# Moving sums, PSUM banks and a first softmax in the order of an eight-core Conformer layer

## The diff under test

It makes four moves in the order of work; no arithmetic changes.

- Of the sums of weight blocks of group 2, which VectorE makes between the 8 accumulations of group 0, the third to fifth go from behind accumulations 2, 3 and 4 (counted from 0) to behind accumulations 6 and 7.
- In group 1 ScalarE does the Silu of the gate ahead of the rounding of the next weight pieces, not behind it.
- The memory keys go to PSUM banks 4 to 7, the memory values to 2 and 3, the totals for the norm to 0 and 1, and the waits of those that use the banks next change with them.
- Scores, maxima, exponentials and normalisation of softmax item 0 go from the first pass of the loop to a place ahead of the last of the four value units.

```diff
             def total():
...
                 for half in range(2):
-                    b = bank(4 + half)[:, 0:HN]
+                    b = bank(half)[:, 0:HN]
...
-                pe.wait_ge(acc_done, KT * (GROUPS - 1) + 6 + t // 2 + 1)
+                pe.wait_ge(acc_done, KT * (GROUPS - 1) + 4 + t // 2 + 1)
                 for k in range(KT):
-                    mm = step(bank(t)[:, 0:MEM], weight(u, k * P, P), both(mem_hi, mem_lo, ALL, k), k == 0, k == KT - 1)
+                    mm = step(bank(4 + t)[:, 0:MEM], weight(u, k * P, P), both(mem_hi, mem_lo, ALL, k), k == 0, k == KT - 1)
...
-                        mm = step(bank(6 + m), both(mem_hi, mem_lo, ALL, k, slice(m * P, (m + 1) * P)),
+                        mm = step(bank(2 + m), both(mem_hi, mem_lo, ALL, k, slice(m * P, (m + 1) * P)),
                                   weight(u, i * BANK, BANK), k == 0, k == KT - 1)
...
             for t in range(CT):
 
-                pe.wait_ge(mk_out, t + 1)
+                if t >= 2:
+                    pe.wait_ge(mv_out, t - 1)
...
                     for c in range(2):
+                        pe.wait_ge(mk_out, c + 1)
                         for i in range(4):
...
             def turn_queries(src, b, n):
                 pe.wait_ge(q_out, n + 1)
-                pe.wait_ge(mv_out, n + 1)
+                pe.wait_ge(mk_out, n + 3)
...
             def scores(n):
                 if n == 0:
-                    pe.wait_ge(v_out, 1)
+                    pe.wait_ge(k_out, PAIRS)
...
             pe.wait_ge(qt_out, 2)
             for j in range(4):
+                if j == 3:
+                    scores(0)
                 u = U_V + j
                 lo_wait(pe, u)
...
             for n in range(ITEMS + 1):
-                if n < ITEMS:
+                if 0 < n < ITEMS:
                     scores(n)
...
             def deviation():
                 act.wait_ge(total_done, 2)
-                nc.scalar.activation(split(std[:]), halves(4), ACT.Sqrt, bias=eps[:],
+                nc.scalar.activation(split(std[:]), halves(0), ACT.Sqrt, bias=eps[:],
...
             for kind, g, i in STEPS:
+                if kind == "up" and g == 1 and i >= UPS - 2:
+                    gate_silu(g, UPS - 1 - i)
                 round_pieces(step_piece(kind, g, i) + F_CUT)
...
-                    if i >= UPS - 2:
+                    if g > 1 and i >= UPS - 2:
                         gate_silu(g, UPS - 1 - i)
...
-                copy(mk[:, t, :], bank(t)[:, 0:MEM], mk_out)
+                copy(mk[:, t, :], bank(4 + t)[:, 0:MEM], mk_out)
...
-                copy(mv[m][:], bank(6 + m), mv_out)
+                copy(mv[m][:], bank(2 + m), mv_out)
...
-            load_table(ACT.Exp)
-            after(U_V + 3)
-            split_hi(U_GATE + 2 + CUT)
...
+            load_table(ACT.Exp)
+            exps(0)
+            after(U_V + 3)
+            split_hi(U_GATE + 2 + CUT)
...
             for n in range(ITEMS + 1):
-                if n < ITEMS:
+                if 0 < n < ITEMS:
                     exps(n)
...
-                        make_sums(piece_up(2, (2, 2, 5, 7, 9, 9, 9, 9)[i]))
+                        make_sums(piece_up(2, (2, 2, 2, 2, 2, 2, 5, 9)[i]))
...
-            dve.wait_ge(ct_hi_done, 1)
-            cut(ct_lo[:], ct[:], ct_hi[:], ct_lo_done)
-
-
-            split_lo(U_GATE + 2)
-            dve.wait_ge(w_used, U_V + 4)
...
+            maxima(0)
+            split_lo(U_GATE + 1)
+            dve.wait_ge(ct_hi_done, 1)
+            cut(ct_lo[:], ct[:], ct_hi[:], ct_lo_done)
+
+
+            split_lo(U_GATE + 2)
+            normalise_probs(0)
+            dve.wait_ge(w_used, U_V + 4)
...
             for n in range(ITEMS + 1):
-                if n < ITEMS:
+                if 0 < n < ITEMS:
                     maxima(n)
...
-                if n < ITEMS:
+                if 0 < n < ITEMS:
                     normalise_probs(n)
```

More of the change, by code:

```diff
@@ L900, in _, with scores @@
                     turn_queries(mq_tok, 7, 1)
+            def scores(n):
+                if n == 0:
+                    pe.wait_ge(k_out, PAIRS)
+                elif n <= MEM_ITEMS:
+                    pe.wait_ge(exp_done, n)
+                else:
+                    pe.wait_ge(max_done, n)
+                if n < MEM_ITEMS:
+                    for e in range(2):
+                        h = 2 * n + e
+                        mm = nc.tensor.matmul(bank(3)[:, e * MEM:(e + 1) * MEM], mqt[:, h, :], mk[:, h, :],
+                                              start=True, stop=True)
+                else:
+                    h = n - MEM_ITEMS
+                    r, t = slice(DH * (h % 2), DH * (h % 2 + 1)), h // 2
+                    for i in range(2):
+                        mm = nc.tensor.matmul(bank(3 + i)[:, 0:HN], qt[r, t, :], keys[r, t, i * HN:(i + 1) * HN],
+                                              start=True, stop=True)
+                mm.then_inc(qk_done, 1)
             pe.wait_ge(qt_out, 2)
             for j in range(4):
+                if j == 3:
+                    scores(0)
                 u = U_V + j
@@ L944, in _ @@
             gate(1)
-            def scores(n):
-                if n == 0:
-                    pe.wait_ge(v_out, 1)
[L950 to L965, removed]
             def turn_probs(n):
@@ L1874, in normalise_probs @@
                 i.then_inc(norm_done, 1)
+            maxima(0)
[5 more added lines that the diff above has]
+            dve.wait_ge(w_used, U_V + 4)
+            for r in range(LT):
+                if r == 2:
+                    split_lo(U_GATE + CUT)
+                nc.vector.tensor_copy(vals[:, r, :], bank(V_BANK[r])).then_inc(v_out, 1)
             def cut_out(m):
```

## What the kernel has to compute

```python
x = x + 0.5 * swiglu_ffn(rms_norm(x, ffn1_norm), w_up1, w_down1)
h = rms_norm(x, mix_norm)
u_conv, qkv, mq, g_logits = split(h @ w_in)
y_conv = conv_module(u_conv, ...)            # GLU, depthwise conv of 31 taps, LayerNorm, swish, projection
y_att = chunked_attention(q, k, v, ...)      # 8 heads, band of 576 keys, relative bias
y_mem = memory_attention(mq, rms_norm(mem, mem_norm), mem_w_kv, mem_w_o)   # 4 heads, 256 memory tokens
gates = sigmoid(g_logits + b_gate)           # one gate a branch
x = x + (gates[0] * y_conv + gates[1] * y_att + gates[2] * y_mem) @ w_out
x = x + 0.5 * swiglu_ffn(rms_norm(x, ffn2_norm), w_up2, w_down2)
return rms_norm(x, final_norm)
```

## Where the time went without the edit

| | before |
|---|---|
| time, median of 3 runs (lowest, highest) | 773.6 us (773.15, 774.09) |
| the profiled execution: its own time, span | 772.43 us, 770.6 us |
| spans of the 8 cores | 769.2 to 770.6 us |
| TensorE matmul busy | 751.6 us (98%) |
| VectorE busy | 644.7 us (84%) |
| ScalarE busy | 403.7 us (52%) |
| GpSimd busy | 319.0 us (41%) |
| the chain that ended last | TensorE 75%, VectorE 15%, issue 4%, ScalarE 4%, DMA 1% |

### Profiler output for the unedited kernel

The page is one execution under the profiler, slowest core; times in us unless marked ns, Lnnn a source line. Parts: engine busy times, 40 slices in busy tenths (PEclk is TensorE's granted clock), DMA queues, the critical chain, the costliest instruction groups (busy, mean ns, idle before and its releaser), DMA issues.

```text
span 770.6 us, 11912 instructions; the slowest of 8 cores (769.2 to 770.6 us)
## 1 busy us (share of the span) xinstructions
PE 751.6 (98%) x4426; PEld 684.8 (89%) x4426; DVE 644.7 (84%) x892; ACT 403.7 (52%) x637; POOL 319.0 (41%) x220
## 2 busy tenths in 40 slices
PE   7999899999999999999999999999999998899996
PEld 5789899999999999999999998999877776688885
DVE  4889779998989898989896689699468889999996
ACT  3543463444443434343434355552356677887885
POOL 0347887968686868686868500100001200000000
PEclk9999999999999999999999999999999999999999
DMA  8257040404040404040403394792049899899991
GB/s 270 89 187 220 4 137 29 146 20 141 24 137 28 138 28 137 28 137 30 137 28 126 88 290 143 251 324 88 27 149 293 290 295 289 265 317 324 324 329 40
DMA packets 41697, 122.29 MB, mean 159 GB/s; under 512 B 3880, under 2 KB 4008, under 8 KB 41384
## 3 DMA queue, kind: packets, MB, share of 16 engines
q1 hardware_dynamic: 38304, 111.95, 45.4%
q10 hardware_dynamic: 3336, 9.59, 3.9%
HBM read 121.00 MB, written 3.15 MB: 161 GB/s over the span
## 4 chain that ended last, share of the span: by engine, by line
PE 75%; DVE 15%; issue 4%; ACT 4%; DMA 1%; POOL 0%; SPq 0%; ACTq 0%; DVEq 0%
PE ps L662 23%; PE ps L664 23%; PE ps L663 23%; DVE w_lo L485 6%; PE ps L848 2%; PE ps L718 2%; ACT w_hi L1135 2%; DMA x<-x_in 1%; DVE x L1716 1%; DVE sums_a L1594 1%; DVE s_lo L543 1%; DVE probs L1862 1%; DVE row_sums L1609 1%; ACT probs L1408 0%; POOL f_lo L549 0%
## 5 line engine op out<-in xcount | busy, mean ns | idle before, releaser
L662 PE MATMUL ps<-s_hi,f_hi 128*128 128x320 f32 x560 | 173.8, 310 | 2.1 <-DVE x L1716 2.1
L663 PE MATMUL ps<-s_lo,f_hi 128*128 128x320 f32 x560 | 173.4, 310 | 0.0
L664 PE MATMUL ps<-s_hi,f_lo 128*128 128x320 f32 x560 | 173.3, 309 | 0.0
L549 POOL TENSOR_TENSOR f_lo<-w_raw,f_hi 128x512 fp32r<-128x512 f32 x84 | 122.6, 1471 | 25.0 <-ACT f_hi L1144 25.0
L662 PE MATMUL ps<-hid_hi,f_hi 128*128 128x320 f32 x352 | 109.5, 311 | 0.3 <-DVE x L1716 0.2
L664 PE MATMUL ps<-hid_hi,f_lo 128*128 128x320 f32 x352 | 108.6, 309 | 0.0
L663 PE MATMUL ps<-hid_lo,f_hi 128*128 128x320 f32 x352 | 108.6, 309 | 0.0
L662 PEld LDWEIGHTS ps<-s_hi,f_hi 128*128 128x128 f32 x560 | 105.7, 189 | 2.5 <-DVE x L1716 2.4
L663 PEld LDWEIGHTS ps<-s_lo,f_hi 128*128 128x128 f32 x560 | 105.7, 189 | 0.1
L664 PEld LDWEIGHTS ps<-s_hi,f_lo 128*128 128x128 f32 x560 | 105.7, 189 | 0.0
L485 DVE TENSOR_TENSOR w_lo<-w_raw,w_hi 128x1024 fp32r<-128x1024 f32 x80 | 97.9, 1245 | 5.2 <-ACT w_hi L1135 3.9
(11 more groups left out here) (224 smaller groups left out, 1546.7 us busy)
## 6 DMA issues: line engine op xcount, KB each, us to landing
w_raw<-weights SPq DMA_DIRECT2D x153, 512.0 KB, 5.7
w_wide<-weights SPq DMA_DIRECT2D x54, 512.0 KB, 7.5
x<-x_in SPq DMA_DIRECT2D x8, 320.0 KB, 8.3
bias_rows<-rel_ext ACTq DMA_DIRECT2D x1, 2560.0 KB
bias<-bias_rows ACTq DMA_DIRECT2D x8, 320.0 KB, 6.3
gates<-b_gate ACTq DMA_DIRECT2D x1, 1536.0 KB, 10.5
mem_tok<-mem_in ACTq DMA_DIRECT2D x1, 1024.0 KB, 5.0
w_raw<-weights SPq DMA_DIRECT2D x2, 256.0 KB, 6.5
```

The lines of the kernel that those rows point to most:

```text
L549: nc.gpsimd.tensor_tensor(f_lo[:, f_slot(p), :], whole_piece(p)[0], f_hi[:, f_slot(p), :].bitcast(F32), ALU.subtract).then_inc(f_lo_done, 1)
L662: nc.tensor.matmul(dst, sh, mh, start=start, stop=False)
L663: nc.tensor.matmul(dst, sh, ml, start=False, stop=False)
L664: return nc.tensor.matmul(dst, sl, mh, start=False, stop=stop)
```

## Forecast, written ahead of the run

TensorE was taken to set the pace wherever its operands are ready, with gains at three places where they are not. 2.5 + 1 + 2 = 5.5 us off 773.6 gave 768.1 us, range 764.8 to 771.6.

## On the chip

New time over old: 0.9945, so faster.

| | before | changed |
|---|---|---|
| time, median | 773.66 us (773.15 to 774.09) | 769.74 us (lowest 768.66) |
| ratio, 95% interval | | 0.9945 [0.9931, 0.9959] |
| the profiled execution: its own time, span | 772.43 us, 770.6 us | 769.5 us, 767.7 us |
| spans of the 8 cores | 769.2 to 770.6 us | 765.0 to 767.7 us |

The ratio stands for 4.25 us (3.2 to 5.3 us); its comparison leaves out one execution of 785.53 us, in which two cores ran at a mean clock of 0.96 and were 15 us or more behind the rest.

What follows compares the result with a forecast made beforehand.

Steps and rivals of the forecast that it cites:

- its three terms: Savings at the down-products of group 0 (2.5 us), the memory keys (1 us) and the first memory item's softmax (2 us).
- The down-products of group 0: 75 to 90 us: accumulations no longer wait behind three VectorE sums; 2.5 of 3.2 us lost are won and kept.
- lost products: 75 to 90 us should hold 102 products and holds 80: about 3.2 us, part of it in a clock of 0.94.
- waits for hidden products: Group 0's down-products: some such waiting stays, so only 2.5 of the 3.2 us are taken as gain.
- The forecast of the other side: Later sums delay group 2's pieces, earlier exponentials the gates' weight pieces; gains given back, more sums on path: 776 us; slower 0.05.
- The memory keys: First key product needs accumulations of rows 4 and 5, not the last two; row totals move forward about as much: 1 us.
- The other half of that fear: Gates: ScalarE's earlier exponentials make their weight pieces late, so gains are given back; part of the 776 us case, slower 0.05.
- The early softmax: First memory item's softmax, 2.5 us of VectorE's chain, goes under the last value unit; gates 2 and 3 remain: 2 us.
- The low clock that the forecast named in this stretch: Around the first memory item's softmax: TensorE issues only 29 products in 10 us at a clock of 0.83.
- the sum of the forecast: Whole kernel: 2.5 + 1 + 2 = 5.5 us off 773.6, giving 768.1 us; faster 0.88.

## Looking back

### Why the sum held and two of its three terms did not

The change made the kernel 4.25 us faster (3.2 to 5.3 us), and the main cause is one move: three sums of weight blocks no longer stand between the accumulations that free TensorE's PSUM banks in group 0. With that move and the earlier Silu alone the kernel took 770.0 us against 774.17, a ratio of 0.9947, where the whole change has 0.9945; with the sums alone it took 770.8 us, a ratio of 0.9953.

**The down-products of group 0: forecast 2.5 us, brought 2.7 us and, on some cores, 1.45 us more.** Before, VectorE made three sums between the accumulations (core 5: start us, us, engine, line, operation, tiles):

```profile
81.32 1.85 DVE L1594 TENSOR_TENSOR sums_a<-w_raw 128x512 f32<-128x512 f32 x1
83.10 0.81 DVE L1716 SCALAR_TENSOR_TENSOR x<-ps,x 128x640 f32<-128x640 f32 x1
83.83 1.33 DVE L1594 TENSOR_TENSOR sums_a<-w_raw 128x512 f32<-128x512 f32 x1
85.08 0.81 DVE L1716 SCALAR_TENSOR_TENSOR x<-ps,x 128x640 f32<-128x640 f32 x1
85.82 1.05 DVE L1594 TENSOR_TENSOR sums_b<-w_raw 128x512 f32<-128x512 f32 x1
```

With the change accumulations follow each other (core 1), until VectorE waits for TensorE and not TensorE for it:

```profile
79.50 3.00 DVE L1723 SCALAR_TENSOR_TENSOR x<-ps,x 128x640 f32<-128x640 f32 x4
83.38 0.83 DVE L1723 SCALAR_TENSOR_TENSOR x<-ps,x 128x640 f32<-128x640 f32 x1 [0.88 <-PE ps L664]
...
85.88 0.99 DVE L1601 TENSOR_TENSOR sums_a<-w_raw 128x512 f32<-128x512 f32 x1
```

The forecast counted 3.2 us of lost products and left some of it to waits for hidden products. Those waits did not stay: TensorE's idle time of 2.3 us there went to 0.2 us with the sums alone and, on seven of the eight cores, to nothing with the Silu moved too. What the forecast undersized is the clock, of which it took a part at most. On two cores of the profile of before the products go slower after the idle time; here core 5, TensorE (start us, us, engine, line, operation, tiles):

```profile
85.67 0.31 PE L662 MATMUL ps<-hid_hi,f_hi 128*128 128x320 f32 x1
85.81 0.31 PE L663 MATMUL ps<-hid_lo,f_hi 128*128 128x320 f32 x1
85.96 0.31 PE L664 MATMUL ps<-hid_hi,f_lo 128*128 128x320 f32 x1
88.39 0.64 PE L662 MATMUL ps<-s_hi,f_hi 128*128 128x320 f32 x1 [2.12 <-DVE x L1716]
88.82 0.47 PE L663 MATMUL ps<-s_lo,f_hi 128*128 128x320 f32 x1
89.09 0.47 PE L664 MATMUL ps<-s_hi,f_lo 128*128 128x320 f32 x1
89.36 0.47 PE L662 MATMUL ps<-s_hi,f_hi 128*128 128x320 f32 x1
```

Products of 320 columns start every 0.146 us up to the idle time, and every 0.267 us behind it: 320 / 0.267 us is 1.2 GHz, the lower level. The stretches of core 4 show how far the granted clock fell (the third column from the end):

```profile
75.00:90.00 15.00, 12.67 (x84) 12.14 (x84) 14.28 (x18) 5.23 (x9) 11.83 (x8) 0.99 0.17 60
90.00:105.00 15.00, 15.00 (x94) 15.00 (x94) 6.81 (x13) 9.43 (x19) 9.53 (x7) 0.89 0.19 49
105.00:120.00 15.00, 15.00 (x104) 15.00 (x103) 13.99 (x18) 7.90 (x13) 13.76 (x8) 1.00 0.50 164
```

From group 2's first product to the last accumulation of group 10, cores 4 and 5 took 367.5 us and the six others 366.1, so the drop cost 1.45 us. The time is that of the slowest core, so one core that drops can be enough; 2.7 + 1.45 = 4.15 us is near the 4.1 us that the two moves measured. That the two add up in this way is argued and not shown: in this very execution core 3, which kept its clock, spans 770.4 us and core 5, which didn't, 770.6. The other executions speak for it. In 13 others of the kernel before, the slowest core always had a mean granted clock (over the whole span, so any drop counts) of 0.994 to 0.997 and spanned 772.0 us (median), while cores at 0.999 spanned 769.0; in six with the two moves it is 768.2 against 766.9. So cores that kept their clock gained 2.1 us, and the slowest 3.8. In the profiles the drop was there on two cores of eight in the kernel before, on six in the kernel before without mask additions, and on none of the 32 cores of the four profiles with the sums moved. The Trainium skill's page "TensorE: Matmul & The Clock Gate", section "What's actually happening", says that the clock is set by how busy TensorE has lately been; the traces agree as far as the drop follows the 2.1 us of idle time and goes with it. Why the other cores, with the same idle time, kept their clock isn't settled.

**The forecast of the other side did not come about.** It was feared that sums made later would hold up the weight pieces of group 2. With the change TensorE is busy for 29.84 to 29.92 of the 30 us from 90 to 120 us, with 203 to 205 products (at the pace of 0.146 us there would be 205), so the pieces are in time but for 0.1 to 0.2 us. The other half of that fear, a gain given back in the gates' loop, did come about, by another cause that is told below.

**The memory keys: forecast 1 us, brought 0.1 us.** The step that failed is that the row totals would move forward with the first key product. The totals wait for the squares of the last accumulation, and so does all behind them. Core 5 before:

```profile
455.43 0.36 PE L662 MATMUL ps<-mem_hi,w_hi 128*128 128x256 f32 x1 [0.62 <-DVE x L1716]
...
456.67 1.75 DVE L1553 TENSOR_TENSOR sq_sum<-sq_sum,sq 128x640 f32<-128x640 f32 x2
...
458.47 1.34 PE L702 MATMUL ps<-sq_sum,ones 128*128 128x320 f32 x4
```

and core 1 with the change:

```profile
451.41 0.28 PE L662 MATMUL ps<-mem_hi,w_hi 128*128 128x256 f32 x1
...
453.42 1.74 DVE L1560 TENSOR_TENSOR sq_sum<-sq_sum,sq 128x640 f32<-128x640 f32 x2
...
455.22 1.34 PE L702 MATMUL ps<-sq_sum,ones 128*128 128x320 f32 x4 [0.85 <-DVE sq_sum L1560]
```

The key products start 3.81 us ahead of the totals instead of 3.04, with no wait for an accumulation; but in both kernels the totals follow the end of the squares' addition within 0.1 us, and now TensorE idles 0.85 us ahead of them. The wait was moved. The kernel with the sums and the Silu moved, which keeps the old banks, takes the same 23.3 us from the last accumulation to the convolution as the changed one, so nothing of the 0.1 us is sure to be the banks'. The move wasn't run by itself.

**The early softmax: forecast 2 us, brought 1.6 us by the loop's start and 0.3 us at the end.** The step that failed is to take a gain at the entry of a loop for a gain at its exit. The maxima of the second memory item came 1.63 us nearer to the value units. The low clock that the forecast named in this stretch (0.83) cost nothing up to the loop: it was there on three of the eight cores, and all eight took 23.8 us from the value units' turn to head 0's maxima. Then the loop from head 0's to head 7's maxima took 42.97 us instead of 41.6. In it GpSimd adds a mask to each bias after its load, and these additions fell worse: on three cores the maxima waited 1.2 us for one of them, and weight pieces beside others took 3.6 us instead of 2.36. With the additions left out in both kernels the loop takes 38.1 us in both and the early softmax keeps 1.67 us to the end. How much of the give-back is the later landing of a bias load beside the weight stream and how much the collision itself is open: leaving the addition out takes away both.

The Trainium skill's page "SBUF — State Buffer", section "Who interferes with whom", says that a VectorE instruction with two inputs in SBUF contends with a GpSimd instruction that reads SBUF, and one with at most one SBUF input doesn't, unless it is in a mode that uses both of VectorE's ports, as a `tensor_scalar` can be. The trace agrees: the weight pieces (two SBUF inputs) go from 2.36 to 3.56 us for two, while the maxima (PSUM and SBUF) keep 0.82 us beside an addition (core 0 at 601.83 us). The normalisation, a `tensor_scalar` on one SBUF input, took 1.92 us beside an addition (core 0 at 608.90 us) and 0.55 us otherwise.

That the sum of the forecast, 5.5 us, is near the measured 4.25 us is in part luck, since the errors ran against each other: the clock's 1.45 us were left out, and 2.6 us (0.9 of the keys, 1.7 of the softmax) were counted too much.

### What to carry to other kernels

Ahead of the work that frees a buffer for the bottleneck engine, no other work should stand in the list of the engine that frees it, even if that engine is only 84% busy: here three sums of 1.0 to 1.8 us each cost TensorE 2.3 us and some cores their clock. A gain at one point counts only when it is known what else ends at the next meeting point: where two waits end at the same place (here keys and squares) and one is moved, the other takes over. Ahead of a loop paced by one engine's list, look for the pieces of other engines that share something with it, since their places decide what the loop keeps.

### What the runs showed of the hardware

An idle time of 2.1 us on TensorE was followed on some cores, and not on others with the same idle time, by products at 1.2 instead of 2.4 GHz, at a cost of 1.45 us. Six GpSimd additions of 128x640 elements, 1.5 to 2.7 us each, made a loop 3.5 to 4.9 us longer (38.1 us without them, 41.6 and 42.97 us with them), though GpSimd had 0% of the chain of before; without them 2.0 us of that were lost again behind the loop, so that at the end of the program they cost 1.4 to 2.8 us. Beside an addition VectorE's weight pieces and its `tensor_scalar` ran longer (two pieces 3.56 us instead of 2.36, the other 1.92 instead of 0.55), its maxima from PSUM and SBUF did not.
